# Gating expert results as they leave PSUM, and adding gathered rows straight into x

## The chip, the cores and the metric

The kernel runs on one core of a Trainium2 chip. The metric is the device time of one execution in microseconds (us). Every time here is of that core.

## The reference, cut to what matters

Four layers. Each has a token mixer and then a mixture of 16 experts, of which every token uses two. The output of the experts goes through a gate vector that is the same for all tokens of one condition: `gate` of the 128 context tokens, `gate` of the 256 latent tokens.

```
act = silu(h @ w_gate[e]) * (h @ w_up[e]) * gates[..., e]      # gates: the two routing weights of a token
y   = act @ w_down[e]                                          # summed over the two experts of the token
x   = x + gate[condition of the token] * y                     # adaLN gate, D = 1024 wide
```

Since the gate depends on the token's condition alone, `gate * (w0*y0 + w1*y1)` equals `w0*(gate*y0) + w1*(gate*y1)`.

## The kernel before

**Tiling.** The 384 tokens are three blocks b of 128 (b = 0 is context, b = 1 and 2 are latents); `x[:, b, :]` is 128 x 1024 in SBUF. For the experts the kernel copies tokens to 1280 slots, in 10 blocks (`blk`) of 128 slots: four tiles of 32 slots, each with its own expert. `h_rows` in DRAM holds the normed tokens, and `id_of[:, blk]` says which token stands in each slot; GpSimd's indirect DMAs gather the rows of block 1 to 9 by it. Block 0 is gathered by TensorE with a 0/1 matrix (`gather_rows`), in the middle of which `slot_ids` works out the tokens of blocks 1 and 2 with six matmuls one column wide.

**One block.** TensorE: gate and up products (64 passes of 512 columns, 7 us), the transposes of the next block, the down products of the block before (3.6 us) into PSUM banks 4 and 5, a transpose of the activations. ScalarE copies bank 4 to `ys` (`first_half`, line 1226), VectorE bank 5 (`second_half`, line 1720). TensorE's `block_down(blk)` waits for both copies of block blk-1.

**Stored and late blocks.** Blocks 0 to 7 are stored to `y_slots` in DRAM (POOL, line 947). After the store of block 7 has landed, POOL issues six row gathers (line 975), two for each token block b: the row of the token's first expert into `y_first[b]`, that of its second into `y_sum[b]` (`xn`). Blocks 8 and 9 are not stored: TensorE multiplies them from `ys` by a matrix of weights (`add_late`, 24 passes of 512 columns) into PSUM banks 0 to 5, two banks for each b. The first of these passes need only block 8.

**The sum.** On VectorE, for each b: `gather_up(L, b)` (lines 1303 and 1306, twice each, 512 wide), `add_gated(L, b)` (lines 1316 and 1317, 1024 wide). It is in this order: `gather_up` 0, `add_gated` 0, `gather_up` 1, then in the next layer `norm_scale` 0 (line 1286), `norm_out` 0 (line 1293), `add_gated` 1, and later b = 2. `norm_scale` needs the sum of squares of x by ScalarE (line 1042) and a power by POOL (lines 809 and 810). TensorE's transposes (line 1894) wait for `norm_scale`; then it has 32 passes for the condition's vectors (`mods`) and goes on to the projections of b = 0, which wait for `norm_out`.

**Weights.** SP issues all weight loads in a fixed order, each when its home is free. Homes 13 and 14 are halves of `gbc`: 13 holds `y_first` 0 and 1, 14 the gate. In the next layer 14 is filled once all three blocks have been added (`x_moe_v` at 3 L). All engines run their program in order.

## Time and profile before

| what | us |
|---|---|
| median of 3 runs | 1604.5 |
| lowest, highest | 1602.96, 1608.73 |
| the profiled execution: its time | 1606.29 |
| the profiled execution: its span in the trace | 1604.5 |
| TensorE busy | 1437.3 (90% of the span) |
| VectorE busy | 554.3 (35%) |
| ScalarE busy | 372.3 (23%) |
| GpSimd busy | 226.6 (14%) |
| mean granted TensorE clock | 0.962 of full speed |

The span is what the rows cover, from 0 to 1604.5 us; the 1.8 us between it and the time lie around it. The expert stages end near 410, 781, 1216 and 1580 us. A busy share is a mean over stages; the four ends of the expert stages, where VectorE, POOL and the DMA queues work one after the other, are read by themselves.

### The profile page before, as it was taken

What the parts mean: (1) busy time and instruction counts of PE and PEld (TensorE: products, weight loads), DVE (VectorE), ACT (ScalarE), POOL (GpSimd) and SP (SyncE); (2) the same over time, 40 slices, a digit from 0 to 9 for tenths busy, and PEclk for the clock granted to TensorE, in tenths of its full rate; (3) what the DMA queues carried; (4) which work ended last, traced back from release to release, by engine and by line L of the source; (5) the groups of instructions that cost most, each with busy time, mean ns of one, the idle gap of its engine ahead of it and who ended that gap; (6) DMA issues with size and microseconds to landing.
All of it is one profiled execution on the core that took longest, in us unless ns stands there. A gap on an engine that the chain in (4) does not pass through costs nothing.

```text
span 1604.5 us, 26596 instructions
## 1 busy us (share of the span) xinstructions
PE 1437.3 (90%) x10752; PEld 859.4 (54%) x10752; DVE 554.3 (35%) x1362; ACT 372.3 (23%) x985; POOL 226.6 (14%) x304
## 2 busy tenths in 40 slices
PE   3999997998997997999989999979999999969993
PEld 1876675333675685333564556853336766853331
DVE  0126524211546615211522343242115257251115
ACT  0205421111213602111210343111112037121111
POOL 0100022111122021210200000221111000222102
PEclk9999998999999998999989999979999999979997
DMA  9897147999978138899866502479999780239993
GB/s 327 297 310 269 80 142 272 330 421 417 335 264 264 45 116 298 315 414 421 307 238 234 133 27 87 171 273 331 420 420 368 267 307 2 81 124 326 422 413 114
DMA packets 122788, 417.21 MB, mean 260 GB/s; under 512 B 13659, under 2 KB 55614, under 8 KB 98086
## 3 DMA queue, kind: packets, MB, share of 16 engines
q1 hardware_dynamic: 95414, 345.08, 57.7%
q0 software_dynamic: 20304, 66.47, 12.4%
q10 hardware_dynamic: 6944, 3.91, 0.8%
q8 instruction: 88, 1.44, 0.4%
q14 instruction: 38, 0.31, 0.1%
HBM read 389.21 MB, written 28.76 MB: 261 GB/s over the span
## 4 chain that ended last, share of the span: by engine, by line
PE 73%; DMA 10%; DVE 7%; issue 4%; ACT 3%; POOL 2%; SPq 1%; DVEq 0%; ACTq 0%; POOLq 0%
PE bank L1837 63%; DMA ring<-in_w_mod 4%; PE bank L2007 3%; PE bank L2171 2%; ACT pp L1159 2%; DMA y_slots<-kT 2%; DMA xn<-y_slots,row_of 1%; PE bank L1894 1%; DMA hT<-h_rows,id_of 1%; DMA ids<-own_id,row_of 1%; POOL small L810 1%; DMA id_of<-ids 1%; DVE xn L1306 1%; DVE gbc L1303 1%; PE bank L2055 1%
## 5 line engine op out<-in xcount | busy, mean ns | idle before, releaser
L1837 PE MATMUL bank<-ring,pp 128*32 128x512 f32 x2304 | 357.6, 597 | 16.1 <-issue 11.9
L1837 PE MATMUL bank<-ring,hT 128*128 128x256 f32 (+3 forms) x998 | 235.3, 395 | 4.2 <-DVE kT L1602 2.6
L1837 PEld LDWEIGHTS bank<-ring,hT 128*128 128x128 f32 x998 | 183.0, 193 | 53.7 <-issue 27.9
L1837 PE MATMUL bank<-work,pp 128*32 128x512 f32 x800 | 186.8, 598 | 3.4 <-DVE kT L1720 2.8
L1837 PEld LDWEIGHTS bank<-ring,pp 128*32 128x32 f32 x2304 | 96.9, 110 | 157.3 <-issue 155.6
L1837 PE MATMUL bank<-ring,xn 128*128 128x256 f32 x768 | 168.2, 380 | 0.0
L1837 PEld LDWEIGHTS bank<-ring,xn 128*128 128x128 f32 x768 | 145.0, 190 | 19.4
L1837 PE MATMUL bank<-V,pp 128*32 128x512 f32 x544 | 129.1, 600 | 0.3 <-DVE pp L1710 0.3
L1727 DVE TENSOR_TENSOR pp<-bank,pp 128x256 f32<-128x256 f32 x40 | 17.0, 425 | 296.8 <-ACT pp L1236 296.8
L1159 ACT ACTIVATE pp<-bank,neg_max 128x384 f32<-128x384 f32 x192 | 96.6, 524 | 13.3 <-DVE neg_max L1618 10.1
L1837 PE MATMUL bank<-ring,condT 128*32 128x256 f32 x1168 | 81.3, 425 | 20.0 <-DMA ring<-in_w_mod 20.0
L907 POOL TENSOR_TENSOR x<-x,pp 128x256 f32<-128x256 f32 x48 | 38.3, 798 | 387.5 <-DVE pp L1691 387.5
L1837 PEld LDWEIGHTS bank<-work,pp 128*32 128x32 f32 x800 | 46.9, 110 | 78.2 <-issue 77.2
L1618 DVE TENSOR_REDUCE neg_max<-bank 128x1 f32<-128x384 f32 x192 | 78.9, 459 | 14.2 <-PE bank L1837 14.2
L1837 PE MATMUL bank<-kT,work 64*128 64x384 f32 (+3 forms) x384 | 79.3, 446 | 4.7 <-ACT work L1147 2.5
L2007 PE MATMUL bank<-ident,pp 128*128 128x128 f32 x448 | 70.0, 282 | 11.6 <-ACT pp L1159 7.5
L1236 ACT ACTIVATE pp<-bank 128x256 f32<-128x256 f32 x40 | 15.4, 384 | 253.3 <-PE bank L1837 253.2
L1720 DVE COPY kT<-bank 128x512 f32<-128x512 f32 x40 | 27.7, 691 | 133.1 <-PE bank L1837 133.1
L1837 PEld LDWEIGHTS bank<-ring,condT 128*32 128x32 f32 x1168 | 39.6, 122 | 57.1 <-DMA ring<-in_w_mod 21.9
L1691 DVE TENSOR_TENSOR pp<-bank,gbc 128x256 f32<-128x256 f32 x48 | 20.4, 425 | 137.8 <-PE bank L1837 137.8
L2007 PEld LDWEIGHTS bank<-ident,pp 128*128 128x128 f32 x448 | 47.7, 141 | 36.8 <-ACT pp L1159 17.1
L947 POOL DMA_DIRECT2D y_slots<-kT x32 | 18.1, 566 | 309.1 <-DVE kT L1720 295.0
(275 smaller groups left out, 1759.7 us busy)
## 6 DMA issues: line engine op xcount, KB each, us to landing
ring<-in_w_mod SPq DMA_DIRECT2D x73, 1024.0 KB, 9.4
ring<-in_moe_w_gate SPq DMA_DIRECT2D x40, 1024.0 KB, 9.3
ring<-in_moe_w_up SPq DMA_DIRECT2D x40, 1024.0 KB, 12.6
ring<-in_moe_w_down SPq DMA_DIRECT2D x36, 1024.0 KB, 13.1
gbc<-in_w_mod SPq DMA_DIRECT2D x17, 1024.0 KB, 8.8
work<-in_moe_w_down SPq DMA_DIRECT2D x16, 1024.0 KB, 13.2
y_slots<-kT POOLq DMA_DIRECT2D x32, 512.0 KB, 8.8
work<-in_moe_w_gate SPq DMA_DIRECT2D x12, 1024.0 KB, 11.0
```

The source lines that it names most:

```text
L810: nc.gpsimd.tensor_tensor(out, out, exponent(out), ALU.pow).then_inc(done, 1)
L907: nc.gpsimd.tensor_tensor(xs, xs, wo_tmp[:, g % 4, :], ALU.add).then_inc(x_mixed, 1)
L947: pool.dma_start(y_slots[blk * P:(blk + 1) * P, :], ys[:, blk % 2, :]).then_inc(y_out[blk % 2], 16)
L1159: ins = nc.scalar.activation(pp[:, 0, odd, at:at + w], job_bank(("S", L, j, half, odd))[:, c0:c0 + w], ACT.Exp, bias=neg_max[:, h, b:b + 1 ...
L1303: link(V_.scalar_tensor_tensor(out=y_first[b][:, cols], in0=y_first[b][:, cols], scalar=wk_early[:, 0, b:b + 1], in1=bank[COMB[b][half]][: ...
L1618: last = V_.tensor_reduce(neg_max[:, h, b:b + 1], job_bank(key)[:, c0:c0 + w], AX.X, ALU.max, negate=True)
L1691: V_.tensor_tensor(wo_tmp[:, g % 4, :], job_bank(key)[:, 0:UC], gbc[:, 0, COND[b], u * UC:(u + 1) * UC], ALU.mult).then_inc(wo_mul, 1)
L1720: V_.tensor_copy(ys[:, blk % 2, 512:1024], bank[5][:, :]).then_inc(y_v, 1)
L1727: V_.tensor_tensor(act_sb[:, slot, :], bank[slot][:, DE:2 * DE], sil[:, slot, :], ALU.mult).then_inc(act_full, 1)
L1837: return pe.matmul(out, lhsT, rhs, start=start, stop=stop)
L2007: ins = pe.transpose(bank[4 + odd][:, t * P:(t + 1) * P], pp[:, 0, odd, 512 * half + t * P:512 * half + (t + 1) * P], ident[:, :])
L2171: ins = pe.transpose(bank[6 + k // 4][:, k % 4 * P:(k % 4 + 1) * P], xg[:, slot, k * P:(k + 1) * P], ident[:, :])
```

## The change

Four things are changed.

1. **Gate per slot.** For every block VectorE builds `slot_gate` (in `xn[:, 2, :]`): the gate of the condition of the token in each slot (`gate_of_slots`, two operations 1024 wide). `conditions` turns slot ids into 0/1 factors.
2. **Eviction.** VectorE evicts both banks, multiplied by `slot_gate` (`gated_out`). ScalarE's copy is gone.
3. **The sum.** `add_rows(L, b, k)` adds one gathered row set times its weight into x (1024 wide), as soon as that gather alone has landed; `add_late(L, b)` adds the two PSUM banks into x (512 wide, twice). `gather_up` and `add_gated` are gone. The gathers of b = 2 wait for the eviction of block 9, since their target is where `slot_gate` was.
4. **Ids and homes.** `slot_ids` works out the ids of block 0 as well (nine matmuls for six). Home 14 is free at `mixed`, that is after b = 0; the load of the final norm's vector waits for b = 0 alone.

```diff
@@ SP @@
                     elif slot == 13:
-                        sp.wait_ge(comb_used, 3 * L - 1)
+                        sp.wait_ge(x_moe_v, 3 * L - 1)
                     elif slot == 14:
-                        sp.wait_ge(x_moe_v, 3 * L)
+                        sp.wait_ge(mixed, L)
@@ POOL @@
                 for b in range(NB):
-                    for k, dst in enumerate((y_first, y_sum)):
+                    if b == 2:
+                        pool.wait_ge(y_hi, BLOCKS * (L + 1) + 1)
+                    for k, (dst, landed) in enumerate(((y_first, first_in), (y_second, second_in))):
                         nc.gpsimd.indirect_dma_start(dst[b], None, y_slots, rows_at(row_of[:, k, b:b + 1]),
-                                                     bounds_check=last_stored, oob_is_err=False).then_inc(y_in[b], 16)
+                                                     bounds_check=last_stored, oob_is_err=False).then_inc(landed[b], 16)
-            pool.wait_ge(comb_used, 3 * DEPTH - 1)
+            pool.wait_ge(x_moe_v, 3 * DEPTH - 2)
             pool.dma_start(gbc[:, 0, 0, :], A["final_norm"].partition_broadcast(P)).then_inc(x_in, 16)
@@ ScalarE @@
-                    if blk > 0:
-                        first_half(blk - 1)
-                first_half(BLOCKS - 1)
@@ VectorE @@
+            def add_rows(L, b, k):
+                rows, landed = ((y_first, first_in), (y_second, second_in))[k]
+                dve.wait_ge(landed[b], 16 * (L + 1))
+                link(V_.scalar_tensor_tensor(out=x[:, b, :], in0=rows[b], scalar=wk_early[:, k, b:b + 1],
+                                             in1=x[:, b, :], op0=ALU.mult, op1=ALU.add))
+            def add_late(L, b):
                 for half in range(2):
                     cols = slice(half * 512, (half + 1) * 512)
                     dve.wait_ge(comb_full, 6 * L + 2 * b + half + 1)
+                    ins = V_.tensor_tensor(x[:, b, cols], x[:, b, cols], bank[COMB[b][half]][:, :], ALU.add)
+                ins.then_inc(x_moe_v, 1)
+            def conditions(first_blk, last_blk):
+                V_.tensor_scalar(of_cond[:, 0, first_blk:last_blk], id_of[:, first_blk:last_blk], P - 0.5, None,
+                                 ALU.is_lt)
+                link(V_.tensor_scalar(of_cond[:, 1, first_blk:last_blk], id_of[:, first_blk:last_blk], P - 0.5, None,
+                                      ALU.is_ge))
+            def gate_of_slots(L, blk):
+                for evacuated in (y_lo, y_hi):
+                    dve.wait_ge(evacuated, BLOCKS * L + blk + 1)
+                link(V_.tensor_scalar(slot_gate, gbc[:, 1, 0, :], of_cond[:, 0, blk:blk + 1], None, ALU.mult))
+                link(V_.scalar_tensor_tensor(out=slot_gate, in0=gbc[:, 1, 1, :], scalar=of_cond[:, 1, blk:blk + 1],
+                                             in1=slot_gate, op0=ALU.mult, op1=ALU.add))
                 norm_scale(2 * L, 0)
                 if L == 0:
                     mod_columns(0, 0)
+                else:
+                    add_rows(L - 1, 2, 0)
+                    add_rows(L - 1, 2, 1)
                 for n, (what, at) in enumerate(opening(L)):
                     if what == "norm":
                         norm_out(2 * L, at)
                         if at == 0 and L > 0:
-                            add_gated(L - 1, 1)
+                            add_late(L - 1, 2)
-                    if n == 1 and L > 0:
-                        gather_up(L - 1, 2)
-                        add_gated(L - 1, 2)
-                def second_half(blk):
+                def gated_out(blk):
                     n = BLOCKS * L + blk
                     dve.wait_ge(y_full, n + 1)
                     ...
-                    V_.tensor_copy(ys[:, blk % 2, 512:1024], bank[5][:, :]).then_inc(y_v, 1)
+                    for half, evacuated in enumerate((y_lo, y_hi)):
+                        cols = slice(half * 512, (half + 1) * 512)
+                        V_.tensor_tensor(ys[:, blk % 2, cols], bank[4 + half][:, :], slot_gate[:, cols],
+                                         ALU.mult).then_inc(evacuated, 1)
                     if blk > 0:
-                        second_half(blk - 1)
+                        gated_out(blk - 1)
+                    gate_of_slots(L, blk)
                     if blk == 2:
                         late_rows(L)
-                second_half(BLOCKS - 1)
-                gather_up(L, 0)
-                dve.wait_ge(gate_in[1], 32 * (L + 1))
-                add_gated(L, 0)
+                if L == DEPTH - 1:
+                    add_rows(L, 0, 0)
+                gated_out(BLOCKS - 1)
+                if L < DEPTH - 1:
+                    add_rows(L, 0, 0)
+                add_rows(L, 0, 1)
+                add_late(L, 0)
                 ...
                 dve.sem_inc(mixed, 1)
-                gather_up(L, 1)
+                add_rows(L, 1, 0)
+                add_rows(L, 1, 1)
+                add_late(L, 1)
@@ PE @@
-                    for k in range(2):
+                    for blk in range(3):
                         for b in range(NB):
-                            ins = mm(bank[3][:, k:k + 1], near[:, b, k * P:(k + 1) * P], beyond[:, b:b + 1],
-                                     b == 0, b == NB - 1)
+                            at = first_of[:, b, :] if blk == 0 else near[:, b, (blk - 1) * P:blk * P]
+                            ins = mm(bank[3][:, blk:blk + 1], at, beyond[:, b:b + 1], b == 0, b == NB - 1)
```

How rows move on VectorE at the end of an expert stage (layer 0): these are the rows of the kernel before, from the activation product of block 9 on. `kT` is the home of `ys`, `gbc` and `xn` of the gathered rows.

```order
283 L1727 TENSOR_TENSOR pp<-bank,pp 128x256
284 L1720 COPY kT<-bank 128x512 x2
285 L1303 SCALAR_TENSOR_TENSOR gbc<-gbc,wk_early,bank 128x512
286 L1306 SCALAR_TENSOR_TENSOR xn<-xn,wk_early,gbc 128x512
287 L1303 SCALAR_TENSOR_TENSOR gbc<-gbc,wk_early,bank 128x512
288 L1306 SCALAR_TENSOR_TENSOR xn<-xn,wk_early,gbc 128x512
289 L1316 TENSOR_TENSOR xn<-xn,gbc 128x1024
290 L1317 TENSOR_TENSOR x<-x,xn 128x1024
```

And the same place in the changed kernel (its line numbers are its own):

```order
305 L1733 TENSOR_TENSOR pp<-bank,pp 128x256
306 L1725 TENSOR_TENSOR kT<-bank,xn 128x512 x2
307 L1487 TENSOR_SCALAR xn<-gbc,of_cond 128x1024
308 L1488 SCALAR_TENSOR_TENSOR xn<-gbc,of_cond,xn 128x1024
309 L1725 TENSOR_TENSOR kT<-bank,xn 128x512 x2
310 L1295 SCALAR_TENSOR_TENSOR x<-gbc,wk_early,x 128x1024
311 L1295 SCALAR_TENSOR_TENSOR x<-xn,wk_early,x 128x1024
312 L1303 TENSOR_TENSOR x<-x,bank 128x512 x2
```

Each block has two evictions on VectorE in place of one, a pair of gate operations between them, and the sum is four operations in place of six, of which only the last two read the late products.

The opening of layer 1 on VectorE, before:

```order
361 L1286 TENSOR_SCALAR xn<-x,small 128x1024
362 L1293 TENSOR_SCALAR hT<-bank,amul,modc 128x128 x4
363 L1316 TENSOR_TENSOR xn<-xn,gbc 128x1024
364 L1317 TENSOR_TENSOR x<-x,xn 128x1024
365 L1286 TENSOR_SCALAR xn<-x,small 128x1024
366 L1303 SCALAR_TENSOR_TENSOR work<-work,wk_early,bank 128x512
```

And in the changed kernel:

```order
382 L1280 TENSOR_SCALAR xn<-x,small 128x1024
383 L1295 SCALAR_TENSOR_TENSOR x<-work,wk_early,x 128x1024
384 L1295 SCALAR_TENSOR_TENSOR x<-xn,wk_early,x 128x1024
385 L1287 TENSOR_SCALAR hT<-bank,amul,modc 128x128 x4
386 L1303 TENSOR_TENSOR x<-x,bank 128x512 x2
387 L1280 TENSOR_SCALAR xn<-x,small 128x1024
```

The two row additions of b = 2 have moved ahead of `norm_out` of b = 0 (line 1293 before, 1287 now).

## Rows read from the trace of the kernel before

In a timeline a row is start us, length us, engine, line, operation, out<-in, partitions x elements, count, and in brackets the idle time ahead and what ended it.

**Rows 1.** The chain that ended last, page of the profile, by engine

```profile
PE 73%; DMA 10%; DVE 7%; issue 4%; ACT 3%; POOL 2%; SPq 1%; DVEq 0%; ACTq 0%; POOLq 0%
```

**Rows 2.** The chain in order of time, end of layer 0: start us, us, what

```profile
384.04 9.01 DMA y_slots<-kT
...
395.26 7.45 DMA xn<-y_slots,row_of
...
402.73 0.76 DVE gbc L1303
```

**Rows 3.** VectorE's instructions in order of time there: start us, us

```profile
411.93 0.75 DVE L1286 TENSOR_SCALAR xn<-x,small 128x1024 f32<-128x1024 f32 x1
413.43 1.37 DVE L1293 TENSOR_SCALAR hT<-bank,amul,modc 128x128 f32<-128x128 f32 x4 [0.75 <-PE bank L1894]
```

**Rows 4.** TensorE's instructions in order of time there

```profile
395.71 0.62 PE L1837 MATMUL bank<-work,pp 128*32 128x512 f32 x2 [0.69 <-DVE kT L1720]
...
399.28 10.85 PE L1837 MATMUL bank<-kT,hT 128*128 128x512 f32 x24
412.74 1.09 PE L1894 MATMUL bank<-ident,xn 128*128 128x128 f32 x8 [2.61 <-DVE xn L1286]
...
416.06 7.17 PE L1837 MATMUL bank<-ring,hT 128*128 128x256 f32 x32
```

**Rows 5.** TensorE, opening of layer 2

```profile
784.42 1.97 PE L1894 MATMUL bank<-ident,xn 128*128 128x128 f32 x8 [3.23 <-DVE xn L1286]
```

**Rows 6.** TensorE, opening of layer 3

```profile
1219.02 1.09 PE L1894 MATMUL bank<-ident,xn 128*128 128x128 f32 x8 [2.94 <-DVE xn L1286]
```

**Rows 7.** VectorE, end of layer 1

```profile
774.73 0.75 DVE L1303 SCALAR_TENSOR_TENSOR gbc<-gbc,wk_early,bank 128x512 f32<-128x512 f32 x1 [3.36 <-DMA xn<-y_slots,row_of]
```

**Rows 8.** VectorE, end of layer 2

```profile
1209.35 0.75 DVE L1303 SCALAR_TENSOR_TENSOR gbc<-gbc,wk_early,bank 128x512 f32<-128x512 f32 x1 [3.09 <-DMA xn<-y_slots,row_of]
```

**Rows 9.** Stretches: PE, PEld, DVE, ACT, POOL busy, granted clock, DMA share

```profile
784.50:790.50 6.00, 6.00 (x48) 3.26 (x48) 3.72 (x6) 2.64 (x6) 0.00 (x0) 0.52 1.02 408
1219.00:1224.00 5.00, 4.98 (x48) 2.66 (x48) 3.72 (x6) 2.00 (x5) 0.00 (x0) 0.66 1.10 348
```

**Rows 10.** TensorE, start of layer 0's experts

```profile
266.33 1.40 PE L1837 MATMUL bank<-beyond,pp 128*128 128x1 f32 x12
```

**Rows 11.** VectorE around block 2 of layer 0

```profile
308.17 2.03 DVE L1496 TENSOR_SCALAR xn<-slot_no,row_late,wk 128x256 f32<-128x256 f32 x6
...
315.21 0.42 DVE L1727 TENSOR_TENSOR pp<-bank,pp 128x256 f32<-128x256 f32 x1 [4.02 <-ACT pp L1236]
```

**Rows 12.** POOL at the same time

```profile
309.40 1.06 POOL L931 DMA_INDIRECT hT<-h_rows,id_of  x1 [0.30 <-issue]
```

**Rows 13.** POOL, norm of b = 0 at the opening of layer 1

```profile
409.90 0.47 POOL L809 TENSOR_SCALAR small<-small 128x1 f32<-128x1 f32 x1 [8.43 <-ACT xn L1042]
```

**Rows 14.** VectorE, end of the kernel

```profile
1569.91 0.69 DVE L1720 COPY kT<-bank 128x512 f32<-128x512 f32 x1 [4.07 <-PE bank L1837]
...
1573.67 0.75 DVE L1303 SCALAR_TENSOR_TENSOR gbc<-gbc,wk_early,bank 128x512 f32<-128x512 f32 x1 [0.17 <-PE bank L1837]
...
1585.22 1.28 DVE L1815 SCALAR_TENSOR_TENSOR xn<-x,small,gbc 128x1024 f32<-128x1024 f32 x1 [1.77 <-DMA gbc<-in_final_norm]
...
1590.81 1.23 DVE L1317 TENSOR_TENSOR x<-x,xn 128x1024 f32<-128x1024 f32 x1
```

**Rows 15.** POOL, end of the kernel

```profile
1563.99 1.05 POOL L975 DMA_INDIRECT gbc<-y_slots,row_of  x1 [9.10 <-DMA y_slots<-kT]
...
1595.75 0.53 POOL L1010 DMA_DIRECT2D out_y_sample<-xn  x1 [0.48 <-DVE xn L1815]
```

**Rows 16.** Landing of the first gather of the last layer (last column: us)

```profile
gbc<-y_slots,row_of POOLq DMA_INDIRECT x1, 4.3
```

**Rows 17.** Landing of the last gather of layer 2

```profile
xn<-y_slots,row_of POOLq DMA_INDIRECT x1, 9.5
```

**Rows 18.** Groups of instructions of the page

```profile
L1691 DVE TENSOR_TENSOR pp<-bank,gbc 128x256 f32<-128x256 f32 x48 | 20.4, 425 | 137.8 <-PE bank L1837 137.8
```

More of the change, by code:

```diff
@@ L434, in build @@
         y_first = [gbc[:, 0, b, :] for b in range(2)] + [work[:, 3 * KC * UC:3 * KC * UC + D]]
-        y_sum = [xn[:, b, :] for b in range(NB)]
+        y_second = [xn[:, b, :] for b in range(NB)]
+        slot_gate = xn[:, 2, :]
         late = [xn[:, k, 0:NB * LATE * P].rearrange("p (b n) -> p b n", b=NB) for k in range(2)]
@@ L475, in build @@
             ("const_in", "cond_in", "x_in", "cache_in", "cols_ready", "out_done"))
-        gate_in, y_in = [sem("gate_in0"), sem("gate_in1")], [sem(f"y_in{b}") for b in range(NB)]
+        gate_in = [sem("gate_in0"), sem("gate_in1")]
+        first_in, second_in = [sem(f"first_in{b}") for b in range(NB)], [sem(f"second_in{b}") for b in range(NB)]
         mod_stored, mod_copied, mod_cols_in = [sem("mod_stored0"), sem("mod_stored1")], sem("mod_copied"), sem("mod_cols_in")
@@ L1219, in turned_rows @@
                         .then_inc(xT_a, 1)
-                def first_half(blk):
-                    n = BLOCKS * L + blk
-                    act.wait_ge(y_full, n + 1)
-                    act.wait_ge(ys_free, n + 1)
-                    nc.scalar.copy(ys[:, blk % 2, 0:512], bank[4][:, :]).then_inc(y_a, 1)
                 turned_rows(BLOCKS * L, 0)
```

58 lines of the change are left out of this document (26 added, 32 removed).

## The prediction

> **What bounds the kernel now.** I read the page first. The chain that ended last lies on TensorE for 73% of the span, on DMA for 10% and on VectorE for 7% [rows 1]. The change takes nothing off TensorE, so it can only gain where VectorE, POOL or the gathers hold TensorE up. Then I read the chain in order of time at the end of a layer. In layer 0 it leaves TensorE for the store of block 7 (9.01 us), goes on to the gather of b = 0's second rows (7.45 us) and to VectorE at 402.73 [rows 2]. VectorE's additions for b = 0 and 1 and its scaling at 411.93 follow [rows 3], and TensorE starts its transposes at 412.74, after 2.61 us of idleness [rows 4]. So at this place the wait that ends last is VectorE's. From the landed gather to the transposes it is 412.74 - 402.73 = 10.01 us; at the next two layer ends 784.42 - 774.73 = 9.69 and 1219.02 - 1209.35 = 9.67 [rows 5 to 8]. At the end of the kernel everything behind the last products lies on VectorE, POOL and the output DMA [rows 14, 15].
>
> **Durations taken.** A copy out of a bank, 512 wide, is 0.69 us [rows 14]. The product of a bank with a gate, 256 wide, is 0.425 us [rows 18]; 512 wide is not in the trace. It lies between the copy's 0.69 and the 0.75 of the three-operand form [rows 14]; I take 0.69, the plainer form being nearer. Two in a row without a wait overlap a little: 1.31 us. A three-operand form 1024 wide in SBUF is 1.28 us [rows 14], 1.31 with its wait. A scalar product 1024 wide is 0.75 us [rows 3].
>
> **Inside the blocks: nothing.** Each block adds to VectorE 0.62 us of eviction and 2.03 of gate operations; block 2, the fullest, gets 0.35 of conditions as well, 3.0 us in all, where VectorE has 4.02 us idle before its next product [rows 11]. Without that cover it would cost the excess over about 4 us that TensorE has in transposes and down products. ScalarE loses 0.59 us a block and is not waited for.
>
> **Ids of block 0: +2.8 us.** The twelve passes of one column take 1.40 us [rows 10], 0.117 each; now they are eighteen. They stand in the middle of the gather of block 0, whose copies the first gate product waits for, and ahead of the ids that POOL's gathers wait for. So 0.7 us goes onto the path in each of four layers. At nothing on the lower bound (if they hide behind loads), 1.4 us a layer on the upper (at half the clock).
>
> **Last block, every layer: later first.** TensorE waits 0.69 us for VectorE's eviction of block 8 before the down products of block 9 [rows 4]. That wait grows by 0.62, and block 9's eviction ends 1.31 - 0.69 = 0.62 later still. So the late products end 1.24 us later (in layer 0 at 399.28 + 10.85 + 1.24 = 411.4 [rows 4]). The store of block 7, and with it the gathers of b = 0 and 1, move by 0.62 us.
>
> **Layer ends: -2.2 us.** From the landed gather: one row addition 1.31 (the first is done while the second gather travels), two late additions 1.3, the branch about 0.45, two row additions 2.62, two late additions 1.3, scaling 0.75 and a hop: 7.8 us. In layer 0 that is 402.73 + 0.62 + 7.8 = 411.15, just ahead of TensorE's own 411.4. Against 10.01, 9.69 and 9.67 the transposes come 1.3 us earlier at each of three ends. Behind them a new thing is late: the row additions of b = 2 stand ahead of `norm_out`. Before, TensorE had hT and began the projections at 416.06 [rows 4], 3.4 us after the scaling ended at 412.68. Now `norm_out` starts 2.62 us after the scaling and takes 1.37 [rows 3]: 4.0 us. What is left is 0.9 us in layer 0 (411.15 + 4.0 = 415.15) and about 0.65 in the other two.
>
> **The clock: -2.3 us, between 0 and -4.6.** After the idle stretches of 3.23 and 2.94 us [rows 5, 6] TensorE ran at a granted clock of 0.52 for 6 us and 0.66 for 5 us [rows 9], that is partly at 1.2 instead of 2.4 GHz; the loss is 6 x 0.48 = 2.9 and 5 x 0.34 = 1.7 us. After 2.61 us in layer 0 the transposes took 1.09 us, against 1.97 at the lowered clock [rows 4, 5]: no fall. The long stretch now shrinks to about 0.7 us, but two waits of 1.3 and 0.7 stand before it. Rows do not tell if three short ones keep the clock up; I take half. By the Trainium skill (TensorE: Matmul & The Clock Gate, "What's actually happening") the low clock is the resting state and activity lifts it, which fits rows 9 and would let one hope for the whole 4.6.
>
> **End of the kernel: -6.9 us.** Gathers come early here: issued at 1563.99, the first lands 4.3 us later [rows 15, 16], so by 1568.9 even with the 0.62; its addition (to 1570.25) is over before block 9 is ready for eviction at 1569.91 + 0.62 = 1570.5 [rows 14]. Eviction ends at 1571.85, 1.25 later than before. VectorE waited for the second bank until 1573.67 [rows 14]; now 1574.9. The banks follow each other by 10.85 / 6 = 1.81 us: b = 1 whole at 1578.5, b = 2 at 1582.15. x of b = 0 is done at 1575.6, with the rows of b = 1 at 1578.5, b = 1 at 1579.8, the rows of b = 2 at 1582.5, the final scaling of b = 0 at 1583.8, b = 2 at 1585.1. Before it was 1590.81 + 1.23 = 1592.0 [rows 14]. Square, power, last scaling and the outputs [rows 15] follow unchanged. The final vector's load, waited for at 1585.22, is issued some 5.6 us earlier.
>
> **Loads.** Home 14 is filled some us earlier. TensorE's waits in the openings are ended by VectorE [rows 4 to 6], not by a load: 0.
>
> **Sum.** 2.8 - 2.2 - 2.3 - 6.9 = -8.6 us: the profiled execution's 1606.3 becomes 1597.7. That execution lies 1.8 above the median, 1604.5, so the forecast is **1596 us**. Its own range runs from 1593.6 (clock kept at both ends) to 1598.2 (at neither). A difference of 0.5%, 8 us, is about what can be told from none; the forecast lies on that edge.
>
> **Rivals.**
> - *The gathers of b = 2 hold VectorE up.* They are now issued after block 9's eviction, in layer 0 at about 401.6 and 402.9. With the slowest landing of the rows, 9.5 us [rows 17], the second is there at 412.4, just when VectorE asks for it (411.15 + 1.31). Each us more delays `norm_out` and TensorE by one. What could add it is VectorE holding POOL up: a POOL operation on one column took 0.47 us beside VectorE's additions [rows 13]. Against it: a gather was issued in 1.06 us [rows 12] while VectorE was in an SBUF operation of 2.03 us [rows 11]. If the two additions of 2.6 us held the issue, three ends would lose up to 7.8 us: 1604; with half, 1600. By the rule of the Trainium skill (SBUF — State Buffer, "SBUF: two separate sides") a VectorE operation with two SBUF inputs locks a GpSimd operation that reads SBUF out for its whole length; it speaks for this rival if an issue counts as such, and rows 12 speak against it for the other kind of VectorE operation.
> - *The same wait, much longer: slower.* The three ends' loads crowd the queue and the last gather lands far later. To be 8 us over 1604.5 all gains must go and 8 more: 16.6 / 3 = 5.5 us at each end, a landing of 15 us where 9.5 is the slowest [rows 17]. Time from 1612.
> - *The change gives back elsewhere what it takes.* The block loop or a load stands in for the shortened wait; then nothing but the end's 6.9 less the ids' 2.8 is left, or less: 1600 to 1604.5.
>
> **Chances.** Forecast 0.72, the b = 2 gathers in part 0.14, slower 0.05, given back 0.09. Half of the forecast's lies with the clock kept (1594) and a little of the rest below 1596.5: faster by over 0.5% 0.46, within 0.5% 0.47, slower 0.07. The range 1591 to 1602 leaves out the slower case, the ends of the second and fourth, and a gain over 13 us.
>
> **What would show it.** Gate operations of 0.75 and 1.28 us and evictions of 0.69 each on VectorE; eighteen one-column passes in 2.1 us; a wait of about 1.3 us before block 9's down products; transposes at the openings some 1.3 us earlier against the landed gather, then a short wait of TensorE for `norm_out`; a granted clock near 1 there; x of b = 2 added 7 us earlier in the end. I am wrong if VectorE waits for a b = 2 gather at an opening, if an eviction takes over 0.8 us, or if TensorE waits for activations inside a block.

## The result: 1588.3 us, 1.1% faster, outside the forecast's range

The changed kernel takes 1588.3 us (median of 4 runs, 1583.76 to 1590.71) against 1603.7 for the kernel before on the same chip (4 runs). The ratio is 0.9886, 95% interval 0.9852 to 0.9920. The changed kernel was run again in three later jobs: 0.9892, 0.9916 and 0.9929 of before. Weighted by their intervals the four give 0.9909 ± 0.0016, which is 14.6 us of 1605. The forecast was 8.6 us, with a range of 1591 to 1602 us. Of the 1604.5 us that the forecast started from, the four together leave 1589.9 ± 2.6 us, at the edge of that range. The direction was right, the size was not.

The chain that ended last has moved little: DMA and VectorE have smaller shares, TensorE has a larger one [rows 1]. A whole percent is 16 us, as much as the whole gain, so the shares do not say where it comes from:

```profile
PE 74%; DMA 8%; DVE 6%; issue 4%; ACT 3%; POOL 2%; SPq 1%; POOLq 0%; DVEq 0%; ACTq 0%
```

### The profile page after: what moved, and what is told of

Same layout as the page of the kernel before. It is cut to its first block, busy times and chain, and to the rows that moved or that the text cites. A ratio compares the mean times of both kernels' runs of the same rounds, so it can differ in the third digit from the quotient of the medians.

```text
span 1587.8 us, 26744 instructions
## 1 busy us (share of the span) xinstructions
PE 1432.1 (90%) x10776; PEld 858.5 (54%) x10776; DVE 641.7 (40%) x1474; ACT 351.1 (22%) x945; POOL 245.7 (15%) x304
## 4 chain that ended last, share of the span: by engine, by line
PE 74%; DMA 8%; DVE 6%; issue 4%; ACT 3%; POOL 2%; SPq 1%; POOLq 0%; DVEq 0%; ACTq 0%
PE bank L1857 65%; DMA ring<-in_w_mod 4%; PE bank L2027 3%; PE bank L2191 2%; ACT pp L1163 2%; DMA y_slots<-kT 2%; DMA xn<-y_slots,row_of 2%; PE bank L1914 1%; POOL small L813 1%; DVE hT L1287 1%; PE bank L2203 1%; PE bank L2075 1%; DMA hT<-h_rows,id_of 1%; DVE x L1295 1%; DMA ids<-own_id,row_of 1%
## 5 line engine op out<-in xcount | busy, mean ns | idle before, releaser
L1725 DVE TENSOR_TENSOR kT<-bank,xn 128x512 f32<-128x512 f32 x80 | 51.5, 686 | 121.9 <-PE bank L1857 119.5
L1857 PE MATMUL bank<-ring,condT 128*32 128x256 f32 x1168 | 76.3, 404 | 16.1 <-DMA ring<-in_w_mod 16.1
L1276 DVE COPY work<-bank 128x256 f32<-128x256 f32 (+1 forms) x27 | 13.8, 513 | 140.0 <-PE bank L1857 140.0
```

The lines of the kernel that those rows point to most:

```text
L1725: V_.tensor_tensor(ys[:, blk % 2, cols], bank[4 + half][:, :], slot_gate[:, cols], ALU.mult).then_inc(evacuated, 1)
L1857: return pe.matmul(out, lhsT, rhs, start=start, stop=stop)
```

## The profile after

VectorE at the end of layer 0, in order of time (start us, us):

```profile
396.03 1.29 DVE L1725 TENSOR_TENSOR kT<-bank,xn 128x512 f32<-128x512 f32 x2 [1.73 <-PE bank L1857]
397.24 1.27 DVE L1295 SCALAR_TENSOR_TENSOR x<-gbc,wk_early,x 128x1024 f32<-128x1024 f32 x1
398.76 1.28 DVE L1295 SCALAR_TENSOR_TENSOR x<-xn,wk_early,x 128x1024 f32<-128x1024 f32 x1 [0.25 <-DMA xn<-y_slots,row_of]
400.08 1.29 DVE L1303 TENSOR_TENSOR x<-x,bank 128x512 f32<-128x512 f32 x2
...
405.38 0.75 DVE L1280 TENSOR_SCALAR xn<-x,small 128x1024 f32<-128x1024 f32 x1
406.18 1.29 DVE L1295 SCALAR_TENSOR_TENSOR x<-work,wk_early,x 128x1024 f32<-128x1024 f32 x1
407.84 1.29 DVE L1295 SCALAR_TENSOR_TENSOR x<-xn,wk_early,x 128x1024 f32<-128x1024 f32 x1 [0.38 <-DMA xn<-y_slots,row_of]
409.17 1.36 DVE L1287 TENSOR_SCALAR hT<-bank,amul,modc 128x128 f32<-128x128 f32 x4
```

TensorE at the same place:

```profile
392.13 0.62 PE L1857 MATMUL bank<-work,pp 128*32 128x512 f32 x2 [1.26 <-DVE kT L1725]
...
397.46 9.68 PE L1857 MATMUL bank<-kT,hT 128*128 128x512 f32 x22 [0.64 <-DVE kT L1725]
406.98 1.04 PE L1914 MATMUL bank<-ident,xn 128*128 128x128 f32 x8
...
410.59 1.78 PE L1857 MATMUL bank<-ring,hT 128*128 128x256 f32 x7 [0.27 <-DVE hT L1287]
```

The same start of the projections in the openings of layers 2 and 3:

```profile
781.53 5.50 PE L1857 MATMUL bank<-ring,hT 128*128 128x256 f32 x32 [0.82 <-DVE hT L1287]
...
1213.70 7.17 PE L1857 MATMUL bank<-ring,hT 128*128 128x256 f32 x32 [0.29 <-DVE hT L1287]
```

The waits of 2.61, 3.23 and 2.94 us before the transposes [rows 4 to 6] are gone at all three openings. The scaling, from 405.38, is done by 406.13, and TensorE comes from its late products at 406.98: TensorE's own work now sets the start of the transposes, with some 0.8 us to spare on VectorE. Two short waits stand in their place, 0.64 us for block 9's eviction inside the late products and 0.27, 0.82 and 0.29 us for `norm_out`. The clock, where the kernel before had 0.52 and 0.66 [rows 9] (columns as there):

```profile
777.40:783.40 6.00, 5.18 (x58) 3.64 (x57) 5.26 (x9) 2.54 (x6) 0.73 (x2) 1.00 1.03 371
1210.00:1215.00 5.00, 4.71 (x55) 3.16 (x54) 4.47 (x9) 2.54 (x6) 0.74 (x2) 1.00 1.10 348
```

VectorE at the end of the kernel [rows 14]:

```profile
1556.77 0.75 DVE L1487 TENSOR_SCALAR xn<-gbc,of_cond 128x1024 f32<-128x1024 f32 x1
1557.56 1.28 DVE L1488 SCALAR_TENSOR_TENSOR xn<-gbc,of_cond,xn 128x1024 f32<-128x1024 f32 x1
1558.88 1.28 DVE L1295 SCALAR_TENSOR_TENSOR x<-gbc,wk_early,x 128x1024 f32<-128x1024 f32 x1
1560.70 1.29 DVE L1725 TENSOR_TENSOR kT<-bank,xn 128x512 f32<-128x512 f32 x2 [0.54 <-PE bank L1857]
...
1573.95 1.28 DVE L1303 TENSOR_TENSOR x<-x,bank 128x512 f32<-128x512 f32 x2
1575.15 1.28 DVE L1835 SCALAR_TENSOR_TENSOR xn<-x,small,gbc 128x1024 f32<-128x1024 f32 x1
```

All evictions as a group of the page (busy us, mean ns | idle time ahead):

```profile
L1725 DVE TENSOR_TENSOR kT<-bank,xn 128x512 f32<-128x512 f32 x80 | 51.5, 686 | 121.9 <-PE bank L1857 119.5
```

x of b = 2 is complete 14.85 us after the first late product (1575.23 against 1560.38), before 22.46 (1592.04 against 1569.58).

The span was cut at four kinds of place by the starts of TensorE's rows: id products to first late product (expert stages, four), first late product to projections (layer ends, three), first late product to the end (the tail), and all the rest, whose code is unchanged. Two profiles of the kernel before and four of the changed one, in us:

| | before | before again (e9) | changed | e5 | e12 | e15 | change of means | forecast |
|---|---|---|---|---|---|---|---|---|
| expert stages | 527.2 | 529.5 | 535.8 | 534.7 | 538.2 | 531.9 | +6.8 | +5.3 |
| layer ends | 55.8 | 56.6 | 45.2 | 45.2 | 45.6 | 45.6 | -10.8 | -6.4 |
| tail | 34.9 | 36.7 | 27.4 | 27.4 | 27.4 | 27.4 | -8.4 | -7.5 |
| unchanged code | 986.6 | 982.9 | 979.3 | 991.0 | 980.7 | 981.9 | -1.6 | 0 |
| span | 1604.5 | 1605.8 | 1587.8 | 1598.3 | 1591.9 | 1586.7 | -14.0 | -8.6 |

The forecast column sorts the prediction's terms by place: 4 x (0.7 + 0.62); -2.2 - 2.3 - 3 x 0.62; -6.9 - 0.62. Unchanged code alone scatters by 12 us between executions, so single profiles settle nothing of a few us; layer ends and tail repeat within 0.5 us in the changed kernel. Of the kernel before there is a third sample of both: e1, below, alters nothing in them, and its layer ends take 52.2 us and its tail 37.3. With it the changes of the means are -9.4 and -8.9 us.

## Experiments

Each job timed the kernel before as well, and a ratio is to that. 0.1% is 1.6 us.

**Is the executions' scatter at work? e9, e5, e12, e15: both kernels again.**

> The kernel before itself, unaltered. From late products to projections its first profile took 16.8, 20.2 and 18.8 us at the three layer ends, of which about 3.5 us went with the lowered clock of two openings; the changed kernel takes 14.7 to 15.6 in four profiles. If the first profile was typical, the sum over the three ends is again 54 to 57 us; if the fall of the clock there was chance, it is about 52 us and the layer ends are worth 7 us and not 10.6. The time is that of before within 0.2%.

> The changed kernel itself, unaltered, beside variants of it on one chip. In the first profiles the experts of layer 0 began 4.8 us earlier than before and the three mixers together were 2.5 us shorter, although no code of these parts was changed. If that is scatter of the single execution (the kernel before in its variants began the experts between 263.8 and 267.0 us), the start comes back to about 265 us and the time lies near 1590 to 1592, a gain of 13 to 15 us. If it belongs to the change, the experts start at 262 again and the time is 1588 or less.

> The changed kernel itself, a third time, as the base for the run with more work on VectorE and for the gain with more executions: 0.985 to 0.992 of before. Over layer ends 45 to 46 us in sum, end of the kernel 27.4 us from the late products, expert stages 533 to 536 us. The start ahead of the experts, which is unchanged, lies anywhere between 261 and 270 us.

> The changed kernel itself as the base of this job: 0.986 to 0.992 of before. Block 9's eviction starts 0.3 to 0.8 us after the first late product in all four ends, if the third pair's wait keeps the signal on time.

The kernel before gave 1.0009 (0.9978 to 1.0041), the changed one the ratios above. The start ahead of the experts, 261.6 us in the first profile, was 269.8 in e5, 267.2 in e12: its 4.8 us were scatter. The layer ends of e9 sum to 56.6 as expected, but not for the reason expected. No opening lost its clock (transposes to projections 3.32 us each). TensorE stood still inside the late products instead. VectorE and TensorE of e9, end of layer 0:

```profile
395.26 0.69 DVE L1720 COPY kT<-bank 128x512 f32<-128x512 f32 x1 [2.47 <-PE bank L1837]
403.19 0.69 DVE L1720 COPY kT<-bank 128x512 f32<-128x512 f32 x1 [7.24 <-remote]
```

```profile
399.69 1.12 PE L1837 MATMUL bank<-kT,hT 128*128 128x512 f32 x2
404.02 9.68 PE L1837 MATMUL bank<-kT,hT 128*128 128x512 f32 x22 [3.21 <-DVE kT L1720]
```

Both copies of block 9 wait for the signal that TensorE sets with block 9's last down product, and ScalarE's starts first. ScalarE in the first profile of the kernel before, then in e9:

```profile
399.41 0.59 ACT L1226 COPY kT<-bank 128x512 f32<-128x512 f32 x1 [3.91 <-PE bank L1837]
402.98 0.58 ACT L1226 COPY kT<-bank 128x512 f32<-128x512 f32 x1 [7.07 <-remote]
```

In the first profile it starts 0.13 us after the first late product; here (402.98 - 399.69) 3.29 us after it, with the records of all down products where they were. The profile names no releaser (remote), but the trace's record of the semaphore itself settles which wait it was: the update that comes with block 9's down products stands 3.27 us after the first late product in e9 and 0.10 us after it in the first profile. In the four profiles of kernels with six gathers in a row (before, e9, e1, e2) ScalarE's copy started 0.1 to 3.3 us after the first late product at 16 ends, 1.5 in the mean; in a fifth such kernel, e10, it was 2.1 to 3.0 us at all four ends. In the four of the changed kernel VectorE's eviction started 0.3 to 0.8 us after it.

**The change's parts put into the kernel before: e1 (ids), e10 (evictions).**

```diff
-                    for k in range(2):
+                    for blk in range(3):
                         for b in range(NB):
-                            ins = mm(bank[3][:, k:k + 1], near[:, b, k * P:(k + 1) * P], beyond[:, b:b + 1],
-                                     b == 0, b == NB - 1)
+                            at = first_of[:, b, :] if blk == 0 else near[:, b, (blk - 1) * P:blk * P]
+                            ins = mm(bank[3][:, blk:blk + 1], at, beyond[:, b:b + 1], b == 0, b == NB - 1)
```

> The kernel before, with the ids of block 0 worked out as well (nine one-column products in place of six); nothing else. Ids theory: block 0's first gate product comes 0.65 to 0.7 us later after the start of the ids in each layer, so 2.7 us slower in all, 1606 to 1607 against 1603.7. Rival, hidden: the products of layers 1 and 2 wait for loads anyway and the whole costs under 1 us. Its trace is also a second sample of how early layer 0's experts start: if that start lies within 1 us of the kernel before, the 4.8 us by which the changed kernel was early there came from the change; if it moves by several us with unchanged code ahead of it, it is scatter of the granted clock and of one load.

Ratio 0.9993 (0.9953 to 1.0033). Block 0 begins 5.84 us after the ids' start in place of 5.17: +0.67 in each layer, as priced (0.7), too little for the time to tell.

```diff
-                    nc.scalar.copy(ys[:, blk % 2, 0:512], bank[4][:, :]).then_inc(y_a, 1)
+                    V_.tensor_copy(ys[:, blk % 2, 0:512], bank[4][:, :]).then_inc(y_a, 1)
...
+                    if blk < STORED:
+                        link(V_.tensor_scalar(xn[:, 2, :], x[:, 2, :], wk[:, 0, 0:1], None, ALU.mult))
+                        link(V_.scalar_tensor_tensor(out=xn[:, 2, :], in0=x[:, 1, :], scalar=wk[:, 0, 0:1],
+                                                     in1=xn[:, 2, :], op0=ALU.mult, op1=ALU.add))
```

> The kernel before with one part of the change alone, on VectorE inside the blocks: both banks evicted by VectorE, ScalarE's copy gone, and two operations of the size of the gate operations in blocks 0 to 7 (their result is used by nothing). By the prediction the blocks cost nothing and the last block 1.24 us in each of four layers: 5 us, 0.3%. If the blocks cost something too (four profiles of the changed kernel have expert stages 6 us longer in sum, of which the ids explain 2.7 us and the wait before block 9's down products 2.5), it is 6 to 8 us.

Ratio 1.0026 (0.9994 to 1.0058), +4 us where 5 were expected; the interval parts 5 neither from 8 nor from nothing. The stages of the blocks took 532.6 us, 4 more than before. Not all of the time need come from them: with late signals at all four ends, this profile's layer ends took 59.3 us and its tail 39.9.

**Layer ends of the kernel before, cured one by one: e2 (clock), e13 (signal), e17 (both).**

TensorE, ahead of the transposes (e2, e17), and POOL, ahead of the gathers (e13, e17):

```diff
+                        if at == 0 and L > 0:
+                            for _ in range(4):
+                                mm(bank[7][:, 0:256], ident[:, :], wr[:, :, :].rearrange("p k e -> p (k e)"), True, True)
                         norm_turn(2 * L, at)
...
                 for b in range(NB):
+                    if b == 2:
+                        pool.wait_ge(y_v, BLOCKS * (L + 1) + 1)
```

> The kernel before, with four products 256 wide (1.8 us at full clock, result unused) on TensorE where it idles 2.6 to 3.2 us ahead of the transposes at the openings of layers 1 to 3. Clock theory: the granted clock stays near 1 in the 6 us behind the transposes of layers 2 and 3, and the kernel is 4 to 5 us faster (about 1599) without any gate or addition moved. Rival: the clock falls all the same, time unchanged within 1 us. Second rival: the fall comes from the idle time ahead of block 8's down products, and only one of the openings keeps its clock (2 to 3 us).

> The kernel before with one line of the change alone: POOL issues the two gathers of b = 2 only after VectorE's copy of block 9. In four profiles with all six gathers in a row (before, before again, nine ids, fill) TensorE's signal of block 9's finished down products reached the copies 0 to 3.2 us late in 16 layer ends, 1.5 us in the mean, and TensorE then stood still in the late products; in the changed kernels it was on time in nearly all. If the gathers issued at that moment hold the signal up, all four copies of block 9 start within 0.4 us of the first late product, the late products take 10.8 us at each end, and the time is 4 to 8 us below before. Rival: the delay has nothing to do with these gathers; then copies are late as often as before and the time is within 0.2% of before.

> The kernel before with both cures of its layer ends together: the third pair of gathers waits for block 9 (signals on time) and four products 256 wide, used by nothing, keep TensorE busy ahead of the transposes (clock kept). From late products to projections each of three ends then takes some 16.6 us, 49.8 in sum, where the kernel before had 55.8 and 56.6 and the changed kernel has 45.2 to 45.7. If clock and late signals are what made the change worth more than forecast, the time falls 4 to 6 us below before, that is to 0.9965 or less, and the changed kernel stays 9 us below it. If they are worth nothing in time, as each alone suggests, it is within 0.2% of before.

e2: 0.9992 (0.9973 to 1.0011), clock kept at all three openings, layer ends 52.2 us. The same 52.2 stand in e1, which has neither cure and kept its clock too. e13: 1.0005 (0.9978 to 1.0032). Its copies start 0.1 to 0.7 us after the first late product at all four ends and the late products run through; VectorE and TensorE, end of layer 0:

```profile
397.19 0.69 DVE L1722 COPY kT<-bank 128x512 f32<-128x512 f32 x1 [4.17 <-PE bank L1839]
```

```profile
396.75 10.95 PE L1839 MATMUL bank<-kT,hT 128*128 128x512 f32 x24
410.00 1.09 PE L1896 MATMUL bank<-ident,xn 128*128 128x128 f32 x8 [2.30 <-DVE xn L1288]
```

So the third pair's wait does keep the signal on time, but TensorE then waits 2.30 us at the transposes: a late signal is partly paid out of that wait. One opening of e13 still lost its clock, after a wait of 2.98 us (layer ends 51.8). e17: **0.9962 (0.9937 to 0.9987)**, 6 us faster, with 2 to 10 inside the interval, layer ends 50.5. Each cure alone is not told from nothing, both together are. The intervals of e2 and e13 reach 0.9973 and 0.9978, so how the 6 us divide is not settled.

**The lead of the row additions taken away: e4, e18.**

```diff
                 dve.wait_ge(landed[b], 16 * (L + 1))
+                dve.wait_ge(comb_full, 6 * L + 2 * b + 2)
```

In e18 the line stands under `if L < DEPTH - 1`. In e4 it holds for all layers, and the last layer's first row addition comes behind block 9's eviction, as in the others.

> The changed kernel, but each row addition waits also for both late products of its block, so nothing of the sum runs ahead of TensorE's late products; the gate in the eviction stays. Overlap theory: the end of the kernel loses 2.6 to 3 us and each layer end 1.5 to 2.5, so 1595 to 1598. Rival, count theory: the gain comes from there being fewer and shorter operations behind the products, not from running ahead; then at most 2 us is lost (1590).

> The changed kernel with the row additions waiting for the block's two late products, in layers 0 to 2 alone; the last layer keeps its lead. In the run with all four layers the three ends took 52.7 us in place of 45.5 and the end of the kernel 30.2 in place of 27.4. If both show in the time as in the rows, this one lies 7 us above the changed kernel (0.9955 of before against 0.991) and 3 us below the run with all four. If the ends are hidden by waits for loads later on, it is the same as the changed kernel.

e4: 0.9962 (0.9939 to 0.9986), e18: 0.9944 (0.9918 to 0.9970), against 0.9909. VectorE and TensorE of e4, end of layer 0:

```profile
401.83 1.28 DVE L1296 SCALAR_TENSOR_TENSOR x<-gbc,wk_early,x 128x1024 f32<-128x1024 f32 x1 [3.07 <-PE bank L1855]
```

```profile
410.41 1.09 PE L1912 MATMUL bank<-ident,xn 128*128 128x128 f32 x8 [1.83 <-DVE xn L1280]
```

The rows have landed and wait 3.07 us for the products, and TensorE's wait at the transposes is back. Layer ends 52.7 and 52.8 us, tail 30.2 in e4 and 27.4 in e18. In each, one opening lost its clock again (granted clock 0.72 over the 6 us from the transposes), after a wait of 1.93 us; TensorE of e4, opening of layer 2:

```profile
784.52 1.92 PE L1912 MATMUL bank<-ident,xn 128*128 128x128 f32 x8 [1.93 <-DVE xn L1280]
```

Of the 14.6 us about 8.5 (0.9962 - 0.9909) are this lead; by the two intervals it is 4 to 13.

At the end of the kernel the rival of the expectation, the count of operations, has the larger part. The lead is worth 2.8 us there (30.2 against 27.4), while e4's tail is 4.7 us shorter than the 34.9 of the kernel before without any lead. Up to 1.8 of the 4.7 is a wait that has gone: in all seven profiles of kernels with the old sum VectorE waits 1.75 to 1.93 us for the final norm's vector (1.77 in [rows 14]), and in none of the others. No run moves that load alone. The rest is the shorter sum.

**Home 14: e3, e7.** The changed kernel with `sp.wait_ge(x_moe_v, 3 * L)` for home 14 in place of `mixed`.

> The changed kernel, home 14 released only after all three blocks are added, as before. If the earlier loads are worth nothing (the prediction), 1588.3 within 1 us. Rival: the earlier loads of layers 1 to 3 took 2 to 4 us out of the mixers; then 1590 to 1592, and the stretch from the projections of a layer to its ids gets longer by that.

> The changed kernel with home 14 filled only when all three blocks are added, a second time and now in one job with the changed kernel. If the early load is worth what the first run suggested (1593.1 against 1588.3 in another job), it is again 3 to 6 us slower than the changed kernel of this job, and TensorE waits somewhere for a load that it does not wait for there. If the load is worth nothing, as predicted, both lie within 2 us, and the layer ends from late products to projections are alike within 0.7 us.

0.9929 (0.9900 to 0.9958) and 0.9863 (0.9796 to 0.9929), weighted 0.9918 ± 0.0027; layer ends 45.5 and 45.2. No worth of the load shows, though the intervals would hide up to some 6 us. The first run's 5 us did not come again beside the changed kernel of the same job (e5: 0.9892). The tail of e3 took 30.5 us where the changed kernel has 27.4: its gathers of the last layer were issued 2 us later against the late products, and the first row addition, which stands ahead of block 9's eviction there, held the eviction up until 1.86 us after the first late product.

**Slack at the layer end now: e6, e11, e14.** e6 lets TensorE wait for each half of an eviction (the same in `block_down`), e11 puts four products of x by one ahead of `add_late(L, 1)` in layers 0 to 2, e14 lets the fifth gather go without the wait. In this order:

```diff
-                            pe.wait_ge(y_lo, n + 2)
-                            pe.wait_ge(y_hi, n + 2)
+                            pe.wait_ge((y_lo, y_hi)[half], n + 2)
...
+                    for _ in range(4):
+                        link(V_.tensor_scalar(x[:, 1, :], x[:, 1, :], 1.0, None, ALU.mult))
...
-                    if b == 2:
-                        pool.wait_ge(y_hi, BLOCKS * (L + 1) + 1)
                     for k, (dst, landed) in enumerate(((y_first, first_in), (y_second, second_in))):
+                        if b == 2 and k == 1:
+                            pool.wait_ge(y_hi, BLOCKS * (L + 1) + 1)
```

> The changed kernel, with TensorE waiting for each half of an eviction by itself (the first half's down and late products wait for the first half alone). The prediction's term was 1.24 us at each layer's end (two waits of 0.62). In the profile of the changed kernel the transposes of the next layer start as the late products end, so TensorE's own work sets the layer end and the time falls by 0.6 to 1.2 us in each of four layers, 2.5 to 5 us in all. Rival: VectorE's additions set the end (as the prediction half expected in layers 1 and 2); then TensorE is done earlier and waits again before its transposes, and only the last layer gains, 1.2 us or less.

> The changed kernel with four scalar products 1024 wide (3.1 us, x times one) put on VectorE ahead of add_late of b = 1 at the ends of layers 0 to 2. In the changed kernel the transposes follow the late products without a wait, and the scaling is ready some 0.8 us before. If TensorE is what bounds the layer end now, 0.8 us of each 3.1 is hidden: 2.3 x 3 = 7 us longer, and the clock falls in none or one opening. If VectorE's chain still bounds it, 9.4 us, and with the clock falling as in the kernel before up to 14.

> The changed kernel with the first gather of b = 2 issued right behind the fourth, so that only the sixth waits for block 9's eviction; the fifth is then issued just when TensorE ends block 9's down products. If the issue at that moment holds the signal up, the eviction of block 9 starts late, by 0.5 to 2 us, in some of the four ends, the late products take up to 13 us there, and the time is 1 to 5 us above the changed kernel. Rival (only what has been issued long before matters, or nothing): evictions start 0.32 us after the first late product as in the changed kernel and the time is the same, or lower by the 0.3 to 0.8 us that projections wait for the rows of b = 2.

e6: 0.9884 (0.9851 to 0.9917) beside e5's 0.9892: no gain shows. Its expert stages took 531.1 us against 535.1 in the mean of the changed kernel, but its layer ends 48.2 against 45.4. Its TensorE, end of layer 0:

```profile
396.07 9.71 PE L1857 MATMUL bank<-kT,hT 128*128 128x512 f32 x22 [0.27 <-DVE kT L1725]
407.36 1.09 PE L1914 MATMUL bank<-ident,xn 128*128 128x128 f32 x8 [1.58 <-DVE xn L1280]
```

The rival held at the layer ends: TensorE is done earlier and then waits, in layer 0 ahead of the transposes, since VectorE waits 2.09 us for its first rows, and at the other two for `norm_out` (1.12 and 1.47 us). e11: 0.9925 (0.9900 to 0.9951) beside e12's 0.9916. The medians are 4 us apart, less than the 7 expected and within both intervals; its profile had 56.6 us at the layer ends, with a granted clock of 0.54 at one opening and 0.72 at another, and was its slowest execution. It shows that 3 us of VectorE work bring the wait and the low clock back, not their price. e14: 0.9926 (0.9901 to 0.9951) beside e15's 0.9929. The fifth gather's target is `work`, not the home of `slot_gate`, so only the sixth has to wait. The fifth was issued around the signal at all four ends, and the signal was late at two of them; VectorE, end of layer 0:

```profile
398.26 1.29 DVE L1725 TENSOR_TENSOR kT<-bank,xn 128x512 f32<-128x512 f32 x2 [3.14 <-PE bank L1857]
```

Late products took 12.8 and 12.7 us there, and these ends 1 us more. In exchange TensorE's wait for `norm_out` was gone at all three openings. The time tells neither.

**A better version: e8, e16.** e6's waits, the three products for the ids of block 0 behind its gate and up products (`first_ids`), and the second row addition of b = 2 behind `norm_out`:

```diff
                     block_gate_up(blk)
+                    if blk == 0:
+                        first_ids()
...
                         norm_out(2 * L, at)
                         if at == 0 and L > 0:
+                            add_rows(L - 1, 2, 1)
                             add_late(L - 1, 2)
```

> The changed kernel with three edits: waits per half as in e6; the ids of block 0 worked out by three products behind the gate and up products of block 0, where TensorE is idle, in place of ahead of them; the second row addition of b = 2 put behind the scaling of b = 0's transposed columns. By the prediction's prices: 0.7 us back in each of four layers (ids), what e6 gives, and at three openings the wait of TensorE before its projections (0.27, 0.82 and 0.29 us in the profile) goes: 4 to 9 us faster than the changed kernel. If the block loop is bound by something else than the path through the ids (a rival: the gathers of block 1 to 3 or loads), the ids give nothing and it is e6's gain plus at most 1.4 us.

> The changed kernel with ids later, waits per half and the second row addition of b = 2 later, a second time with more rounds. The first run gave 0.987 of before with a wide interval. By the prediction's prices it is 4 to 6 us below the changed kernel of this job; if only the gathers and loads bind the block loop, within 2 us of it.

0.9868 (0.9802 to 0.9933) and 0.9862 (0.9824 to 0.9900); in e16's job the changed kernel had 0.9929 (0.9902 to 0.9957). The medians of that job are 1582.9 and 1594.2 us, 11 apart; in e8's job they are 1586.2 and 1594.0. Weighted, the two runs give 0.9864 ± 0.0033 against 0.9909 ± 0.0016: it beats both kernels, the changed one by 7 us, with 1 to 13 inside the intervals, so no more can be said of the 4 to 6 us expected than that they fit. In e8 and e16 expert stages took 530.1 and 529.7 us (535.1 in the mean of the changed kernel), layer ends 44.3 and 42.8 (45.4). TensorE of e16 goes from transposes to projections without a wait:

```profile
408.83 1.04 PE L1916 MATMUL bank<-ident,xn 128*128 128x128 f32 x8
409.79 0.64 PE L1859 MATMUL bank<-b_rows,ident 96*32 96x256 f32 x8
410.25 1.91 PE L1859 MATMUL bank<-ring,condT 128*32 128x256 f32 x32
412.09 4.15 PE L1859 MATMUL bank<-ring,hT 128*128 128x256 f32 x18
```

## Why the prediction was wrong

- **Inside the blocks, nothing.** Right in kind. The 80 evictions take 686 ns each (0.69 was taken), the gate operations 0.75 and 1.28 us.
- **Ids, +2.8.** Right by the rows: 0.67 in each layer (e1). The time of e1 is too wide to tell.
- **Last block, 0.62 and 0.62.** Right: 1.26 us of waiting before block 9's down products, and 0.64 in the late products. The expert stages grew by 6.8 and not 5.3; the 1.5 us over lie inside their scatter of 6 us.
- **End of the kernel, -6.9.** Right to 0.1 us against the profile it was worked from: 27.4 us from the first late product, forecast 27.4. Against the tails of e9 and e1, which late signals had lengthened to 36.7 and 37.3, it is 2 us too small; that the one profile at hand was undisturbed here was luck.
- **Loads, 0.** Nothing speaks against it for home 14 (e3, e7). The load of the final norm's vector did count, up to 1.8 us, inside the term for the end of the kernel.
- **Layer ends and clock, -4.5: the step that failed.** With the shift of the late products they made -6.4; measured were -10.4 against the profile that the forecast was worked from (55.8 to a mean of 45.4), and -9.4 against the mean of three profiles of the kernel before. The step took one execution's losses at the layer ends for the kernel's. Three terms of it were wrong.
  - Clock: I took half of the loss of 4.6 us. The clock was kept at all twelve openings of four changed profiles, so against that execution the other half came too, 2.2 us. But the loss itself comes and goes: of nine openings in the three profiles of the kernel before, two had it, both in the first.
  - Late signals, put at nothing: the prediction let the 24 late products run through in 10.85 us, as they did in its only profile. In e9 they stood still at every end, in e1 at all four as well, by 1 to 3 us. Without either loss the three layer ends of the kernel before sum to 55.8 - 4.5 = 51.3 us, and its tail is 34.9; so clock and signals together cost 4.5 us in the first profile, 7.1 in e9 and 3.3 in e1. That is an estimate from single profiles, 5 us in the mean where 2.3 were forecast. Curing both gave 6 us of time (e17, 2 to 10). The change removes both, the second by a wait that I had looked at only as a danger.
  - Additions: without the clock the ends were to fall to 47.2 us and fell to 45.4, 1.8 more. The second rows of b = 0 could be added 3.06, 3.62 and 2.84 us after the first late product, before 3.45, 4.39 and 4.12, so TensorE was bound by its own late products at all three ends and not in layer 0 alone.

  By the Trainium skill (TensorE: Matmul & The Clock Gate, "What's actually happening") the low clock is the resting state and activity lifts it; that the clock stayed up across the changed kernel's waits of 0.1 to 1.1 us at the openings agrees. Measured against e17, the changed kernel gains 8.5 us (0.9962 to 0.9909), beside 6.3 of the forecast without its clock term.
- **Mechanism.** That VectorE adds rows while late products run was right, and is probably the larger part (e4: 8.5 of 14.6 us, with 4 to 13 inside the intervals). At the end of the kernel alone it is the smaller one, 2.8 of 7.5 us.
- **Rival, the gathers of b = 2 hold VectorE up.** It happened, in small: 0.38, 0.64 and 0.49 us before the last row addition, and so one of the signs of being wrong came true. POOL in the changed kernel, end of layer 0:

```profile
397.59 1.79 POOL L980 DMA_INDIRECT work<-y_slots,row_of  x1 [2.43 <-DVE kT L1725]
399.68 1.23 POOL L980 DMA_INDIRECT xn<-y_slots,row_of  x1 [0.30 <-issue]
```

  The issue at 397.59 took 1.79 us beside a row addition with two SBUF inputs that ended at 398.51, where it took 0.99 in the kernel before. e4, in which that addition waits, parts the two. Its POOL, end of layer 0:

```profile
399.03 0.99 POOL L980 DMA_INDIRECT work<-y_slots,row_of  x1 [2.55 <-DVE kT L1726]
```

  It is 0.99 us again, and so at all four ends of e4. By the Trainium skill (SBUF — State Buffer, "SBUF: two separate sides") such an addition locks a GpSimd operation that reads SBUF out for its whole length; here the issue ended 0.9 us after the addition did, which agrees, and so in this kernel an issue behaves as such an operation.
- **Rivals slower and given back:** neither came.

What remains open: how the 6 us divide between clock and signals, what holds the signals up, how the end of the kernel divides between the shorter sum and the final norm's vector, and 1.6 us in code that nobody changed, which the scatter covers.

## What to carry to other kernels

One profile shows one execution: before a stall is priced from it, look whether a second execution has the same stall or another one at the same place, since what a chain of waits hides changes from run to run. Add what has arrived first and leave only the last operand's addition behind the last producer. When a stall shrinks below what TensorE has to do anyway, its side effects (here the lowered clock) can go too, and the gain can be more than the stall's own length.

## What the runs showed of the hardware

- **A signal can come long after the matmul that sets it.** With six indirect gathers issued in a row around that moment, TensorE's signal came up to 3.2 us later than at its best. With the third pair held back (e13, and the changed kernel) the copies started within 0.9 us of the first late product at 20 of 20 ends. With a fourth gather just ahead (e17, layer 0) or a fifth beside it (e14, two ends of four) it was 1.5 to 1.7 us again. It is no rule, and why is not settled: in the first profile of the kernel before all signals were on time beside the same gathers, and at one end of e1 the signal came 1.0 us after the first late product though the last issue had ended before it. The matmul's record does not show it. The Trainium skill (Perfetto Trace Analysis, "Tensor Engine Instruction (MATMUL, LD_WEIGHTS)") says that this record's end is an estimate and that the signal goes out once PSUM has acknowledged the writes; it names no time for that, and no run here shows where in it the delay lies.
- **A VectorE operation with two SBUF inputs holds up the issue of an indirect gather.** In the first changed profile 26 issues begin with more than 0.3 us left of such an operation, 1024 wide: every one ends 0.86 to 0.91 us after the operation does. Without one an issue takes 0.97 to 1.08 us, and it took 1.06 beside a run of VectorE operations of the kind TENSOR_SCALAR [rows 11, 12]. Half of the 36 gathers of `h_rows` are among the held ones (1.67 us in place of 1.05), since the gate's second operation runs beside them. One gather of e12 is an exception: it was issued 0.04 us after the addition began and took 0.99.
- **The clock can fall after a shorter wait than the kernel before showed.** It was kept through a wait of 2.61 us ahead of the transposes [rows 4], and fell after a wait of 1.93 us at the opening of layer 2 in e4 and in e18.
- **Two cures of which neither alone showed in the time gave 0.4% together** (e2, e13, e17). Each interval is 0.4 to 0.5% wide, so this does not show that one needs the other.
